# A causal convolution shared by ScalarE and VectorE: fifteen of 31 taps as products, added into a second sum, in a one-core Trainium2 kernel of a hybrid conv, SSM and MoE layer

## The chip, the cores and the metric

One core of a Trainium2 chip runs the whole program. The metric is device microseconds of one execution, the median of three runs. The engines are named PE (TensorE, matmuls), DVE (VectorE), ACT (ScalarE), POOL (GpSimd) and SP (SyncE, which here only issues DMAs). Each engine runs its own instructions in program order and waits on semaphores.

## The reference, cut to what matters

One layer over 256 tokens of width 2048, all in float32:

```
mod = silu(c) @ W_ada + b_ada                       # shift1, scale1, gate1, shift2, scale2, gate2
p   = modulate(rms_norm(x)) @ W_in                  # conv value, conv gate, ssm in, ssm gate: 1024 columns each
z   = value * sigmoid(gate)
z   = causal depthwise conv, 31 taps, over 1024 channels, + bias
conv = silu(layer_norm(z));   ssm = S5 diagonal SSM of the other group, gelu, gated
x   = x + gate1 * (concat(rms_norm(conv), rms_norm(ssm)) @ W_out)
x   = x + gate2 * moe(modulate(rms_norm(x)))        # 32 experts, top 2 of 8 in the best of 4 groups
return rms_norm(x)
```

The changed part is the convolution: for channel c and token t, z[t, c] = bias[c] + the sum over 31 taps j of w[j, c] * z_in[t + j - 30, c].

## The kernel before

Channels lie on the 128 partitions, tokens along the free dimension, so 1024 conv channels are eight tiles of 128x256, in two halves of four (`conv[:, 4 * h:4 * h + 4, :]`). Weights stream through a ring of 12 units of 1 MB; SP issues each load when the unit that had its place is consumed.

The stage around the change consists of 25 steps, numbered 3 to 27. In each step PE works through one to three ada units (L828, a part of `c @ W_ada`) and one unit of `W_in` (L845, `chunk_unit`). Four steps make a chunk of 512 columns, which PE builds up in two PSUM banks, 0 and 1. ACT copies a finished chunk out at the end of the chunk's fourth step (`keep_chunk`, L1462), and the next chunk's first matmul waits until its bank is copied (`chunk_stored`). Chunks 0 to 6 are conv gate and value of the second half, gate and value of the first half, the second half of the SSM's input, and the two halves of the SSM's output gate.

Each step has three slots, 3g (ahead of the `W_in` unit), 3g + 1 (in its middle) and 3g + 2 (behind it). In them stand small jobs by a table of slot numbers: `drive` (L876: PE puts the SSM's input into banks 4 to 7), `read` (L892, L895: PE reads the states of one of eight quads of channel groups back, into bank 3, with a skip diagonal that POOL prepares) and `channel_sum` (L863: PE sums over channels for the norms). ACT serves a read with a Gelu (L1466), sum 0 with a copy, a wait for `centred` and a Square (L1476, L1478), sums 1 and 2 with a Sqrt (L1482). ACT goes through the same steps in the same order: `ada_copy` (L1449, where a part of the ada product ends, steps 16, 22 and 27), the jobs of the slots, `keep_chunk`.

DVE's order is written out by hand: for quads 0 to 3 `quad_in` (L1919 to L1924, out of the drive's banks) and `quad_out` (the scans L1937, ending with the states, L1951); then `convolve(1, 0)` and `convolve(0, 1)`, each with the product of value and gate (L1959), the first tap with the bias (L1971) and 30 multiply-adds for each of four tiles (L1975); then `add_tiles(conv)` (L1984), and quads 4 to 7 in between `centre`, `scale_conv` and `norm_conv`, which wait for sums 0, 1 and 2. Reads 6 and 7 and sum 3, for the last quads, stand between PE's first output units (`out_units`, L990, `last_quads`). The output stage ends with L1006, and the expert stage (L1208, L1245, L1257) follows, four experts to a job, whose weights pass through the same ring.

Of the kernel before, what the change touches and what calls it, by code (L numbers as in the profile page):

```python
# [24 lines left out]
ALU = mybir.AluOpType  # L25
ACT = mybir.ActivationFunctionType
# [7 lines left out]
T = 256  # L34
# [3 lines left out]
CT_ = CH // P  # L38
TAPS = 31
# [54 lines left out]
PART_END = [next(g for g in range(STEPS_B) if ADA_FIRST[g + 1] >= KD * (n + 1)) for n in range(3)]  # L94


DRIVE_AT = [9, 11, 17, 25, 60, 68, 75, 82]
READ_AT = [16, 22, 29, 35, 74, 80]
SUM_AT = [66, 73, 81]


def side_jobs(slot):
# [27 lines left out]
def trunk(nc, a, out):  # L130

    ctx = ExitStack()
    with ctx:
# [3 lines left out]
        def sem(name):  # L137
            return ctx.enter_context(nc.semaphore(name))
# [3 lines left out]
        KB = 256  # L142
        arena = sb("arena", [P, 122 * KB])

        def at(kb, words, parts=P):
            o = int(kb * KB)
            return arena[0:parts, o:o + words]
# [22 lines left out]
        bdiag = at(114, 8 * KB).rearrange("p (c r g h) -> p c r g h", c=2, r=PAIRS, g=2)  # L170

        conv = at(16, 8 * KB).rearrange("p (c t) -> p c t", c=CT_)
        sq = at(56, 8 * KB).rearrange("p (c t) -> p c t", c=CT_)
        stat = at(114, 2 * T).rearrange("p (n t) -> p n t", n=2)
        mean_w = at(116, P)
# [170 lines left out]
        states_ready = sem("states_ready")  # L346
        skip_ready = sem("skip_diagonal_ready")
        conv_step = sem("conv_step")
        gated = sem("ssm_gated")
        squares = sem("squares_ready")  # L350
        reduced = sem("tiles_added")
# [333 lines left out]
        def _(pe):  # L685
# [194 lines left out]
            def read(q, sums_kept):  # L880

                if q:
                    pe.wait_ge(side_stored, q)
                else:
                    pe.wait_ge(chunk_stored, 2)
                if sums_kept:
                    pe.wait_ge(sum_kept, sums_kept)
                pe.wait_ge(states_ready, q + 1)
                pe.wait_ge(skip_ready, q + 1)
                b = q % 2  # L890

                mm(ps[:, 3, 0:T], skip[:, :], uT[:, q, :], start=True, stop=False, skip_group_check=True)  # L892
                for c, w, x in ((0, 0, 0), (0, 1, 1), (1, 0, 1), (1, 1, 0)):
                    for r in range(4):
                        last = mm(ps[32 * r:32 * r + 32, 3, 0:T], readT[:, c, q, 32 * r:32 * r + 32],  # L895
                                  rot[:, b, w, r, x * T:(x + 1) * T], start=False,
                                  stop=(c == 1 and w == 1), skip_group_check=True)
                last.then_inc(side_done, 1)
# [172 lines left out]

            def last_quads(m, kk):

                if (m, kk) == (1, 1):
                    read(6, 3)
                if (m, kk) == (3, 1):
                    read(7, 3)
                if (m, kk) == (5, 0):
                    channel_sum(3)

            out_units(range(8), last_quads)
# [244 lines left out]
        def _(act):  # L1326
# [115 lines left out]
            def ada_copy(n):  # L1442

                act.wait_ge(ada_done, 8 + n + 1)
                if n:
                    act.wait_ge(columns_ready, n)
                else:
                    act.wait_ge(col_done, 8)
                nc.scalar.copy(modrow[:, :], ps[:, 2 if n < 3 else 3, :]).then_inc(ada_copied, 1)  # L1449
# [14 lines left out]
            def keep_read_out(q):  # L1464
                act.wait_ge(side_done, q + 1)
                A(uT[:, q, :], ps[:, 3, 0:T], ACT.Gelu_apprx_tanh).then_inc(side_stored, 1)  # L1466

            def side(slot):
                for job, q in side_jobs(slot):
                    if job == "read":  # L1470
                        keep_read_out(q)
                    if job == "sum":
# [10 lines left out]
                        if q == 1:  # L1483
# [4 lines left out]
                            act.wait_ge(swished, CT_)  # L1488
                            A(sq, conv, ACT.Square).then_inc(squares, 1)

            for g in range(FIRST_STEP, STEPS_B):
                if g in PART_END:
                    ada_copy(PART_END.index(g))
                side(3 * g)
                side(3 * g + 1)
                if g % 4 == 3:
                    keep_chunk(g // 4)
                side(3 * g + 2)
                if g == 25:
                    act.wait_ge(parts_ready, 1)  # L1500
                    act.dma_start(col(gate_dram[0]), mod[:, 2, :]).then_inc(gate_stored, 16)
            keep_read_out(6)
            keep_read_out(7)
            act.wait_ge(gate_stored, 16)
            act.dma_start(gate1, gate_dram[0:1, :].to_broadcast([P, D])).then_inc(gate_landed, 16)
# [271 lines left out]
        def _(dve):  # L1777
            V = nc.vector
# [183 lines left out]
            def convolve(h, turn):  # L1962

                z_tiles(h, turn)
                for j in range(TAPS):
                    for i in range(4):
                        c = 4 * h + i
                        done = 4 * (TAPS * turn + j) + i
                        z = zT[:, c, j:j + T]
                        if j == 0:  # L1970
                            ins = V.tensor_scalar(conv[:, c, :], z, cwT[:, c, 0:1], cwT[:, c, TAPS:TAPS + 1],  # L1971
                                                  ALU.mult, ALU.add)
                        else:
                            dve.wait_ge(conv_step, done - 3)
                            ins = V.scalar_tensor_tensor(conv[:, c, :], z, cwT[:, c, j:j + 1], conv[:, c, :],  # L1975
                                                         ALU.mult, ALU.add)
                        ins.then_inc(conv_step, 1)

            def over_tiles(v):
                return v.unsqueeze(1).to_broadcast([P, CT_, T])  # L1980
# [31 lines left out]
            convolve(1, 0)  # L2012
            convolve(0, 1)
            dve.wait_ge(sum_consts, 1)
            dve.wait_ge(conv_step, CT_ * TAPS)
            add_tiles(conv)
            quad_in(4)
            centre()
# [326 lines left out]
```

## Time and profile before

| | |
|---|---|
| median of 3 runs | 1472.71 us (1469.9 to 1472.87) |
| profiled execution | 1473.02 us |
| its span, first to last instruction | 1471.1 us |
| PE, DVE, ACT, POOL busy | 1345.1, 538.8, 166.3, 108.7 us |
| HBM read | 562.62 MB |
| granted PE clock, mean | 0.978 |

The first 140 us are set-up and the first columns of modulation, the steps 3 to 27 run from about 150 to 391 us, the output stage to 537, the experts to the end. A bracket at the end of a timeline row tells how long the engine stood idle ahead of it and what released it.

### The profile page before, as it was taken

How to read it: one execution, taken by the hardware profiler on the slowest of the kernel's cores; microseconds unless marked ns; L12 is line 12 of the kernel's file. 1: busy time of each engine (PE TensorE's matmuls, PEld its weight loads, DVE VectorE, ACT ScalarE, POOL GpSimd, SP SyncE). 2: the span in 40 equal slices, each digit the busy share in tenths (PEclk: the TensorE clock that was granted, in tenths of full speed). 3: DMA queues.
4: the chain of work that ended last, by engine and by line, in shares of the span. 5: the costliest groups of instructions: out<-in, count | busy, mean ns of one | idle time of the engine just before them, and what ended most of it. 6: DMA issues, size and time to landing. Idle time of an engine off the chain costs nothing.

```text
span 1471.1 us, 19330 instructions
## 1 busy us (share of the span) xinstructions
PE 1345.1 (91%) x8088; PEld 614.4 (42%) x8088; DVE 538.8 (37%) x953; ACT 166.3 (11%) x276; POOL 108.7 (7%) x112
## 2 busy tenths in 40 slices
PE   5999999999999989999899899899799899889986
PEld 2766777666544443333333333333233333333321
DVE  4241999999968530111121021021021112112104
ACT  3041100003212240000000000010010000000001
POOL 1000007401100035000000000000000000000000
PEclk9799999999999999999999999999999999999999
DMA  9999866999759789999999999999999999999994
GB/s 345 346 386 397 305 213 250 362 401 381 290 195 364 316 368 413 431 426 428 428 428 428 429 429 429 428 429 429 428 428 428 429 429 429 429 429 429 427 425 194
DMA packets 84942, 565.42 MB, mean 384 GB/s; under 512 B 7736, under 2 KB 7920, under 8 KB 49760
## 3 DMA queue, kind: packets, MB, share of 16 engines
q1 hardware_dynamic: 82848, 561.35, 93.5%
q10 hardware_dynamic: 2048, 3.43, 0.6%
q8 instruction: 32, 0.52, 0.1%
q14 instruction: 14, 0.11, 0.0%
HBM read 562.62 MB, written 2.13 MB: 384 GB/s over the span
## 4 chain that ended last, share of the span: by engine, by line
PE 53%; DMA 23%; PEld 9%; issue 6%; DVE 6%; SPq 2%; PEldq 1%; ACT 1%; DVEq 0%; ACTq 0%
PE ps L1245 16%; PE ps L1208 16%; DMA ring<-in_exp_w_down 10%; PEld ps L845 7%; DMA ring<-in_exp_w_gate 6%; DMA ring<-in_exp_w_up 5%; PE ps L990 4%; PE ps L1163 4%; PE ps L1257 3%; PE ps L845 2%; PE ps L744 2%; DVE arena L1937 2%; PE ps L689 2%; PE ps L705 1%; PE ps L1006 1%
## 5 line engine op out<-in xcount | busy, mean ns | idle before, releaser
L1208 PE MATMUL ps<-ring,arena 128*64 128x512 f32 x1984 | 459.9, 605 | 48.1 <-DMA ring<-in_exp_w_up 34.1
L1208 PEld LDWEIGHTS ps<-ring,arena 128*64 128x64 f32 x1984 | 152.7, 139 | 327.7 <-issue 326.8
L1245 PE MATMUL ps<-ring,arena 128*32 128x512 f32 x2048 | 247.2, 608 | 26.4 <-DMA ring<-in_exp_w_down 19.3
L845 PE MATMUL ps<-arena,ring 128*128 128x256 f32 x896 | 201.6, 382 | 0.3 <-issue 0.3
L845 PEld LDWEIGHTS ps<-arena,ring 128*128 128x128 f32 x896 | 168.0, 190 | 41.3 <-issue 19.6
L1245 PEld LDWEIGHTS ps<-ring,arena 128*32 128x32 f32 x2048 | 58.5, 110 | 177.7 <-issue 176.0
L2223 DVE TENSOR_TENSOR arena<-arena,ps 128x512 f32<-128x512 f32 x64 | 41.0, 684 | 206.5 <-PE ps L1257 206.4
L2198 DVE TENSOR_SCALAR arena<-ps,mod 128x256 f32<-128x256 f32 x56 | 30.4, 544 | 195.0 <-PE ps L1163 195.0
L2212 DVE TENSOR_TENSOR arena<-arena,ps 128x512 f32<-128x512 f32 x16 | 11.0, 687 | 234.1 <-PEq L1214 231.7
L1975 DVE SCALAR_TENSOR_TENSOR arena<-arena 128x256 f32<-128x256 f32 x240 | 96.0, 477 | 0.0
L990 PE MATMUL ps<-ring,arena 128*128 128x512 f32 x192 | 83.8, 594 | 1.3 <-ACT arena L1462 1.3
L1684 POOL TENSOR_SCALAR skip<-ident,vT 128x128 f32<-128x128 f32 x8 | 47.1, 5889 | 289.1 <-PE ps L895 289.1
L2205 DVE TENSOR_TENSOR arena<-ps,arena 128x512 f32<-128x512 f32 x64 | 44.3, 692 | 65.9 <-PEq L1251 65.9
L1163 PEld LDWEIGHTS ps<-arena 128*64 128x64 f32 x896 | 47.8, 136 | 46.9 <-issue 46.1
L1163 PE MATMUL ps<-arena 128*64 128x128 f32 x896 | 61.3, 279 | 4.1 <-issue 4.1
L1257 PE MATMUL ps<-arena 64*128 64x512 f32 x256 | 63.0, 613 | 0.3 <-issue 0.3
L1596 ACT ACTIVATE arena<-ps,mod 128x256 f32<-128x256 f32 x56 | 31.6, 564 | 219.2 <-PE ps L1163 219.2
L990 PEld LDWEIGHTS ps<-ring,arena 128*128 128x128 f32 x192 | 36.1, 190 | 45.6 <-issue 45.5
L705 PE MATMUL ps<-ring,ccol 128*32 128x512 f32 x256 | 37.9, 724 | 16.4 <-DMA ring<-in_w_ada 16.4
L1607 ACT COPY arena<-ps 128x512 f32<-128x512 f32 x16 | 9.4, 585 | 384.7 <-PE ps L689 384.7
L828 PE MATMUL ps<-ring,ccol 128*32 128x512 f32 x384 | 46.5, 597 | 1.4 <-ACT modrow L1449 0.8
L689 PEld LDWEIGHTS ps<-ident,arena 128*128 128x128 f32 (+3 forms) x258 | 31.1, 177 | 35.1 <-issue 32.4
(278 smaller groups left out, 819.6 us busy)
## 6 DMA issues: line engine op xcount, KB each, us to landing
ring<-in_exp_w_down SPq DMA_DIRECT2D x60, 2048.0 KB, 17.1
ring<-in_exp_w_gate SPq DMA_DIRECT2D x59, 2048.0 KB, 15.2
ring<-in_exp_w_up SPq DMA_DIRECT2D x59, 2048.0 KB, 16.3
ring<-in_w_ada SPq DMA_DIRECT2D x96, 1024.0 KB, 10.8
ring<-in_w_in SPq DMA_DIRECT2D x32, 1024.0 KB, 11.2
ring<-in_w_out SPq DMA_DIRECT2D x16, 1024.0 KB, 7.8
ring<-in_exp_w_gate SPq DMA_DIRECT2D x8, 1024.0 KB, 8.0
ring<-in_exp_w_down SPq DMA_DIRECT2D x8, 1024.0 KB, 17.3
```

What stands on the lines that cost most here:

```text
L689: return nc.tensor.transpose(dst, src, ident[0:k, 0:k])
L705: last = mm(ps[32 * j:32 * j + 32, bank, :], ccol[:, k:k + 1].to_broadcast([P, 32]), ring[:, s, j * N:(j + 1) * N], start=(i == 0), stop=( ...
L828: last = mm(ps[32 * j:32 * j + 32, 2, :], ccol[:, k:k + 1].to_broadcast([P, 32]), ring[:, s, j * N:(j + 1) * N], start=(k == 0), stop=(k = ...
L845: last = mm(ps[:, j // 2, (j % 2) * T:(j % 2 + 1) * T], ring[:, s, kk * N + j * P:kk * N + (j + 1) * P], hT[:, k, :], start=(k == 0 and j ...
L990: last = mm(ps[:, OUT_BANKS[c][t], :], src[:, k0 + kk, t * P:(t + 1) * P], ring[:, s, kk * N:(kk + 1) * N], start=first, stop=end, skip_gr ...
L1163: last = mm(dst[:, :, :, t, :], x1p[:, t, k, half], chosen[:, :, t, :, :], start=True, stop=True, skip_group_check=True)
L1208: last = mm(ps[64 * x:64 * x + 64, stage, :], xT[:, k, slot:slot + SLOTS], unit[:, kk * N:(kk + 1) * N], start=(k == 0), stop=(k == KD - 1 ...
L1245: last = mm(ps[dst:dst + 32, 2 + n, :], hidT[pr][:, u, src:src + 32], job_unit(m, x, False)[:, n * N:(n + 1) * N], start=(u == 0), stop=(u ...
L1257: last = mm(ps[:, bank + t, :], wpickT[rows, pr, :], yexp[pr][rows, n, :], start=(pr == 0), stop=(pr == 1), skip_group_check=True)
L1684: gp_.tensor_scalar(skip[:, :], ident[:, :], vT[:, 4, q:q + 1], None, ALU.mult).then_inc(skip_ready, 1)
L1975: ins = V.scalar_tensor_tensor(conv[:, c, :], z, cwT[:, c, j:j + 1], conv[:, c, :], ALU.mult, ALU.add)
L2205: V.tensor_tensor(yexp[pr][:, n, :], ps[:, 2 + n, :], gate2[:, n * N:(n + 1) * N], ALU.mult).then_inc(down_stored, 1)
```

## The change

VectorE keeps taps 0 to 15 as multiply-adds into `conv`. ScalarE multiplies taps 16 to 30, each with four instructions of 128x256 (Identity, with the tap's weight as scale), into `tap_sum` (tap 16) and three tiles of buffer `taps` in turn. VectorE adds each of the last 14 products to `tap_sum` with one instruction over four tiles, and at a half's end joins `tap_sum` to `conv`. The slots of reads, drives and sums change; read 6 moves into the steps, read 7 and sum 3 to earlier output units.

```diff
-DRIVE_AT = [9, 11, 17, 25, 60, 68, 75, 82]
-READ_AT = [16, 22, 29, 35, 74, 80]
-SUM_AT = [66, 73, 81]
+DRIVE_AT = [9, 11, 17, 25, 63, 69, 76, 80]
+READ_AT = [16, 22, 29, 35, 75, 79, 83]
+SUM_AT = [64, 72, 77]
+DVE_TAPS, ACT_TAPS = range(0, 16), range(16, TAPS)
+ADDED = len(ACT_TAPS) - 1
...
+        tap_sum = at(66, 4 * KB).rearrange("p (c t) -> p c t", c=4)
+        taps = [at(70 + 4 * i, 4 * KB).rearrange("p (c t) -> p c t", c=4) for i in range(3)]
...
             def last_quads(m, kk):
 
-                if (m, kk) == (1, 1):
-                    read(6, 3)
-                if (m, kk) == (3, 1):
+                if (m, kk) == (2, 1):
                     read(7, 3)
-                if (m, kk) == (5, 0):
+                if (m, kk) == (3, 2):
                     channel_sum(3)
...
+            def conv_taps(h, turn):
+
+                act.wait_ge(z_ready, turn + 1)
+                if turn:
+                    act.wait_ge(taps_joined, turn)
+                else:
+                    act.wait_ge(side_done, 3)
+                for m, j in enumerate(ACT_TAPS):
+                    dst = taps[(m - 1) % 3] if m else tap_sum
+                    if turn and 1 <= m <= 3:
+                        act.wait_ge(tap_added, turn * ADDED)
+                    if m > 3:
+                        act.wait_ge(tap_added, turn * ADDED + m - 3)
+                    for i in range(4):
+                        c = 4 * h + i
+                        A(dst[:, i, :], zT[:, c, j:j + T], ACT.Identity, scale=cwT[:, c, j:j + 1]).then_inc(tap_ready, 1)
+
             for g in range(FIRST_STEP, STEPS_B):
                 if g in PART_END:
                     ada_copy(PART_END.index(g))
+                if g == 12:
+                    conv_taps(1, 0)
+                if g == 16:
+                    conv_taps(0, 1)
                 side(3 * g)
                 side(3 * g + 1)
                 if g % 4 == 3:
...
-            keep_read_out(6)
             keep_read_out(7)
...
                 z_tiles(h, turn)
-                for j in range(TAPS):
+
+                def own_tap(j):
+
                     for i in range(4):
                         c = 4 * h + i
-                        done = 4 * (TAPS * turn + j) + i
+                        done = 4 * (len(DVE_TAPS) * turn + j) + i
...
+                def add_tap(m):
+
+                    dve.wait_ge(tap_ready, 4 * (len(ACT_TAPS) * turn + m + 2))
+                    if m:
+                        dve.wait_ge(tap_added, ADDED * turn + m)
+                    V.tensor_tensor(tap_sum, tap_sum, taps[m % 3], ALU.add).then_inc(tap_added, 1)
+
+                for j in range(8):
+                    own_tap(j)
+                for m in range(ADDED):
+                    add_tap(m)
+                    if 8 + m < len(DVE_TAPS):
+                        own_tap(8 + m)
+                dve.wait_ge(tap_added, ADDED * (turn + 1))
+                dve.wait_ge(conv_step, 4 * len(DVE_TAPS) * (turn + 1))
+                half = conv[:, 4 * h:4 * h + 4, :]
+                V.tensor_tensor(half, half, tap_sum, ALU.add).then_inc(taps_joined, 1)
...
-            dve.wait_ge(conv_step, CT_ * TAPS)
+            dve.wait_ge(taps_joined, 2)
```

On ACT, from read 3's Gelu (step 11) to the Square that sum 0 asks for, this stood before (L1462 is `keep_chunk`, L1449 `ada_copy`, `ps` the PSUM banks, `modrow` the ada copy's row):

```order
L1466 ACTIVATE arena<-ps 128x256
L1462 ACTIVATE arena<-ps 128x512 x2
L1449 COPY modrow<-ps 128x512
L1462 ACTIVATE arena<-ps 128x512 x2
L1449 COPY modrow<-ps 128x512
L1476 COPY arena<-ps 128x256
L1478 ACTIVATE arena<-arena 128x2048
```

And this stands there now (L1467 is `keep_chunk`, L1454 `ada_copy`, L1511 the products, L1481 and L1483 the copy and the Square of sum 0):

```order
L1471 ACTIVATE arena<-ps 128x256
L1511 ACTIVATE arena<-arena 128x256 x60
L1467 ACTIVATE arena<-ps 128x512 x2
L1454 COPY modrow<-ps 128x512
L1511 ACTIVATE arena<-arena 128x256 x60
L1467 ACTIVATE arena<-ps 128x512 x2
L1481 COPY arena<-ps 128x256
L1483 ACTIVATE arena<-arena 128x2048
L1454 COPY modrow<-ps 128x512
```

Sixty products stand ahead of each of the copies of chunks 3 and 4, and sum 0's copy and Square have moved ahead of the second ada copy.

On PE, from step 20's ada units to step 22's chunk, this stood before (L876 is a drive, L863 a sum, step 22's ada units are the last L828 here):

```order
L828 MATMUL ps<-ring,ccol 32x512 x12
L876 MATMUL ps<-arena 128x256 x8
L845 MATMUL ps<-arena,ring 128x256 x16
L828 MATMUL ps<-ring,ccol 32x512 x12
L845 MATMUL ps<-arena,ring 128x256 x16
L828 MATMUL ps<-ring,ccol 32x512 x12
L863 MATMUL ps<-arena 128x256
L845 MATMUL ps<-arena,ring 128x256 x16
```

And this stands there now (L835 is an ada unit, L852 the chunk, L883 the drive, L870 the sum):

```order
L835 MATMUL ps<-ring,ccol 32x512 x12
L852 MATMUL ps<-arena,ring 128x256 x16
L835 MATMUL ps<-ring,ccol 32x512 x12
L883 MATMUL ps<-arena 128x256 x8
L852 MATMUL ps<-arena,ring 128x256 x8
L870 MATMUL ps<-arena 128x256
L852 MATMUL ps<-arena,ring 128x256 x8
L835 MATMUL ps<-ring,ccol 32x512 x12
L852 MATMUL ps<-arena,ring 128x256 x16
```

Drive 4 has moved behind chunk 5's first step, and sum 0 from behind step 22's ada units into the middle of step 21's chunk.

## Rows read from the trace of the kernel before

**Rows 1.** The page: busy tenths of TensorE in 40 slices.
```profile
PE   5999999999999989999899899899799899889986
```
**Rows 2.** Waits of PE, 300 to 425 us: total, times, longest, us.
```profile
PE ps L892 <- DVE arena L1951: 2.4, 1, 2.4
PE ps L990 <- ACT arena L1462: 1.3, 1, 1.3
PE ps L828 <- ACT modrow L1449: 0.8, 1, 0.8
PE ps L863 <- issue: 0.4, 1, 0.4
```
**Rows 3.** Stretches: length, busy us of PE, PEld, DVE, ACT, POOL; clock, DMA share, GB/s.
```profile
500.00:510.00 10.00, 9.77 (x32) 4.16 (x31) 1.39 (x2) 0.87 (x3) 2.97 (x7) 1.00 0.44 188
```
**Rows 4.** Waits of SP's queue, 290 to 620 us: total, times, longest.
```profile
SPq L596 <- PE ps L1006: 25.8, 4, 16.3
```
**Rows 5.** Timeline of DVE, convolution: start, us for all, what, count.
```profile
219.41 1.23 DVE L1959 TENSOR_TENSOR arena<-arena 128x1024 f32<-128x1024 f32 x1
220.67 1.38 DVE L1971 TENSOR_SCALAR arena<-arena 128x256 f32<-128x256 f32 x4
221.97 47.60 DVE L1975 SCALAR_TENSOR_TENSOR arena<-arena 128x256 f32<-128x256 f32 x120
...
272.78 48.40 DVE L1975 SCALAR_TENSOR_TENSOR arena<-arena 128x256 f32<-128x256 f32 x120
321.28 3.79 DVE L1984 TENSOR_REDUCE arena<-arena 128x256 f32<-128x2048 f32 x1
```
**Rows 6.** Groups by form on ACT, 130 to 560 us: busy us, mean ns, idle before.
```profile
L1462 ACT ACTIVATE arena<-ps 128x512 f32<-128x512 f32 x14 | 7.6, 595 | 96.6 <-PEq L850 96.6
...
L1486 ACT ACTIVATE arena<-arena,vT 128x256 f32<-128x256 f32 x8 | 4.0, 587 | 8.8 <-DVE arena L2000 8.8
...
L1466 ACT ACTIVATE arena<-ps 128x256 f32<-128x256 f32 x8 | 3.1, 384 | 92.2 <-PE ps L895 92.2
...
L1478 ACT ACTIVATE arena<-arena 128x2048 f32<-128x2048 f32 x1 | 1.9, 1910 | 8.2 <-DVE arena L1989 8.2
...
L1482 ACT ACTIVATE arena<-ps,arena 128x256 f32<-128x256 f32 x2 | 0.9, 474 | 4.6 <-PE ps L863 4.5
```
**Rows 7.** Timeline of ACT: read 3's Gelu, and chunk 4's copy.
```profile
229.60 0.38 ACT L1466 ACTIVATE arena<-ps 128x256 f32<-128x256 f32 x1 [0.39 <-PE ps L895]
...
300.79 1.09 ACT L1462 ACTIVATE arena<-ps 128x512 f32<-128x512 f32 x2 [35.41 <-PEq L850]
```
**Rows 8.** Timeline of PE: step 20, and the reads among the output units.
```profile
300.81 2.78 PE L828 MATMUL ps<-ring,ccol 128*32 128x512 f32 x24
...
304.60 7.17 PE L845 MATMUL ps<-arena,ring 128*128 128x256 f32 x32
...
401.32 0.67 PE L892 MATMUL ps<-arena,skip 128*128 128x256 f32 x2
401.92 1.93 PE L895 MATMUL ps<-arena 128*32 128x256 f32 x32
403.79 14.00 PE L990 MATMUL ps<-ring,arena 128*128 128x512 f32 x32
420.14 1.16 PE L892 MATMUL ps<-arena,skip 128*128 128x256 f32 x2 [2.35 <-DVE arena L1951]
421.24 3.07 PE L895 MATMUL ps<-arena 128*32 128x256 f32 x32
```
**Rows 9.** Stretch behind read 7's wait, columns as in rows 3.
```profile
420.00:422.00 2.00, 1.86 (x10) 0.87 (x14) 0.00 (x0) 0.00 (x0) 0.00 (x0) 0.55 0.00 0
```
**Rows 10.** Timeline of DVE: quad_in(4), centre, and the last states.
```profile
324.99 2.27 DVE L1919 TENSOR_TENSOR arena<-ps,arena 128x2048 f32<-128x2048 f32 x1
...
332.15 2.29 DVE L1989 TENSOR_TENSOR arena<-arena 128x2048 f32<-128x2048 f32 x1
...
417.60 2.29 DVE L1951 TENSOR_TENSOR arena<-arena 128x2048 f32<-128x2048 f32 x1
```

More of the change, by code:

```diff
@@ L348, in trunk @@
         conv_step = sem("conv_step")
+        tap_ready = sem("conv_tap_product_ready")
+        tap_added = sem("conv_tap_product_added")
+        taps_joined = sem("conv_tap_sum_joined")
         gated = sem("ssm_gated")
```

## The prediction, made before the changed kernel was run

> **What bounds the kernel now.** I read the page's slices first: TensorE is at nine tenths in nearly every slice [rows 1]. That share says little, so I went to the waits of TensorE between 300 and 425 us, where the changed stage lies. It hardly waits: 2.4 us for VectorE's L1951 ahead of read 7, 1.3 us for the last chunk copy, 0.8 us for an ada copy, and a gap of 0.4 ahead of sum 2 [rows 2]. So in this stage the end is set by TensorE's own row, and VectorE, although full, costs only where one of these waits stands. The DMA does not take up a delay either: at 500 to 510 us it is busy at 0.44, and SP's queue waits 25.8 us there for TensorE's last output units L1006 [rows 3, 4]. From there the expert weights stream without a pause. A microsecond lost by TensorE before 500 us is therefore lost at the end, and one gained is gained. The question is what the change does to TensorE's waits.
>
> **What VectorE saves.** Before, one half's 30 multiply-adds of four tiles run from 221.97 for 47.60 us, 120 instructions at 0.397, and the second half's at 0.403 [rows 5]. The change takes 60 of these from each half (23.8 us) and adds 14 additions and one join over four tiles. The nearest row is the product of value and gate, L1959, also two SBUF tensors of 128x1024: 1.23 us, with the next start 1.26 later [rows 5]. 15 x 1.26 = 18.9, so a half saves 4.9 us if VectorE never waits for a product. This gain lies off the path except at read 7.
>
> **What a product costs on ScalarE.** No row shows Identity from SBUF with a scale pointer. I build it. From PSUM without pointers 256 columns take 384 ns and 512 take 595, so 0.824 ns a column; Square of 2048 columns from SBUF takes 1910, so 256 from SBUF take 1910 - 1792 x 0.824 = 433. One pointer adds 90 (Sqrt with a bias pointer 474 against 384). In a row they overlap: eight Silus of 587 take 4.0 us, 87 ns less each. That gives 0.44 us, 1.76 for a tap [rows 6]. Bounds: 0.30 (384 less the overlap, no pointer) and 0.587 (the Silu with two pointers, no overlap). The Trainium skill ("ScalarE: Activation LUTs", section What ACT_TABLE_LOAD costs) gives 186 ns + 0.833 a column + 93 a pointer and 93 of overlap, an estimate of 0.40 here; the rows' source in SBUF costs some 40 more; by the page the sum below is about 0.5 us smaller.
>
> **How the two engines pace each other.** ScalarE's first products wait behind read 3's Gelu, which ends at 229.98 [rows 7]; VectorE has its first eight taps done at 221.97 + 28 x 0.397 = 233.1, and the second product comes at 233.5. Then eight steps of addition and own tap, 1.26 + 1.59 = 2.85 each, to 256.3; ScalarE is faster than a step and is held by its four tiles of buffer. From there VectorE has only additions (1.26), ScalarE needs 1.76, so its last three products, which start after the ninth addition (257.6), end at 262.9; addition, join and the second product of value and gate take it to 266.7, and its first taps to 268.1 (before: 272.78 [rows 5]). Second half: 1.4 + 11.2 for eight taps, 22.8 for eight steps, 1.26, then 3 x 1.76: ScalarE is done at **308.7**.
>
> **Where it hits TensorE.** ScalarE runs in program order, and conv_taps(0, 1) stands ahead of the copy of chunk 4, which before started at 300.79, as soon as TensorE had finished [rows 7]. Now it starts at 308.7, and its first bank takes 0.6. TensorE has its three ada units of step 20 done at 300.81 + 2.78 = 303.6 [rows 8]; drive 4, which stood there, has moved to slot 63. Then chunk 5 overwrites bank 0 and waits until 309.3: **+5.7 us**, where before there was no wait. Queued behind it on TensorE are drive 4, both first sums, everything. With the ends of the product's price, ScalarE is done at 306.5 to 313.3, and the wait is 3.5 to 10.3.
>
> After the 2.35 us wait at read 7 the granted clock was 0.55 in the next 2 us [rows 9], close to the lower of its two levels (1.2 GHz instead of 2.4): read 7 took 1.16 + 3.07 us, read 6 0.67 + 1.93 [rows 8], 1.6 more. A wait of 5.7 should do the same: **+1.6** (0 to 1.6).
>
> **The second new wait.** Sum 0 moves from slot 66 to 64. On ScalarE it brings a wait for centre and a Square of 1.91 [rows 6] ahead of ada_copy(1), which the first ada unit of the next part waits for in step 22. From the end of drive 4 VectorE needs quad_in, 7.16, and centre, 2.29 [rows 10], then Square 1.91 and the copy 0.6: 12.3 with the signals. TensorE needs only a chunk (7.1), a sum (256 columns like L892, 0.6 to the next start) and two of three ada units (1.9) [rows 8]: 9.6. Wait 2.7 instead of 0.8 [rows 2]: **+1.9** (VectorE is free by then, as add_tiles(conv) ends near 315 and drive 4 near 322). It is longer than the 2.35 that brought the lower clock: **+1.6** (0 to 1.6).
>
> **What goes.** Read 6 now stands between the last chunk and the output units, so the 1.3 us for the last chunk copy are covered by it. Read 7's wait: VectorE's row from quad_in(4) to the last state takes 324.99 to 419.89, 94.9 us [rows 10]. It gains a wait of about 4.9 for sum 1, which TensorE reaches only after step 23's drive and chunk, so the last state stands about 100 us behind drive 4. TensorE's old row from chunk 5, 304.60, to where it began to wait for read 7, 417.8, is 113.2; take off chunk 5 and an ada group, now ahead of drive 4 (9.9), one output unit (7.0, half of the 14.00 row), the old waits (2.5), and add the second new wait with its clock (4.3): 98.1 [rows 8]. Wait 1.0 to 1.9 (bounds 0 to 2.5, for the old and new places of the sums) instead of 2.4; I take 1.0, and no lower clock: -2.4 - 1.6 + 1.0 - 1.3 = -4.3, and -0.4 for the gap ahead of sum 2, which goes with its place [rows 2]. Sums, drives and reads are else the same instructions at other places. More waits of ScalarE's new row: ada_copy(0) stays at about 264.8, and the copy of chunk 3 ends 0.9 later, at 263.8, behind nothing that waits. POOL's skip diagonals stand between the reads as before. SP passes nothing new: its queue waits for TensorE's units and for read 7 as before.
>
> **Sum.** 5.7 + 1.6 + 1.9 + 1.6 - 4.3 - 0.4 = +6.1 us. The profiled execution took 1473.02 us (span 1471.1 and 1.9 around it), 0.3 over the median of 1472.71. 1473.02 + 6.1 = **1479.1 us**. Lowest by the bounds: 3.5 + 0 + 1.9 + 0 - 5.3 - 0.4 = -0.3; highest 10.3 + 1.6 + 1.9 + 1.6 - 2.8 - 0.4 + 1.6 (read 7 at the lower clock after all) = 13.8.
>
> **Rivals.**
> - *Faster.* TensorE never waits for ScalarE: it is free of conv_taps(0, 1) by 303.0 and the Square does not hold ada_copy(1). Then only what goes counts, with read 7's wait gone whole, -5.7 at most, 1467.3. For it: VectorE is lighter by up to 9.8 us. Against: the eleventh addition alone, for which the last product waits, ends near 306 by rows 5. It decides at a ScalarE that is done 5.7 us earlier than worked out. 0.07.
> - *Small loss that is none.* Product at its lower bound and no lower clock: 1473 to 1475.6. 0.11.
> - *The delay is taken up.* Weights that landed during the wait let the DMA get ahead. Against: rows 3 and 4, since buffers are full when TensorE is late. About 1473. 0.06.
> - *More.* Products at 0.587, or the two engines slow each other in SBUF: 10.3 instead of 5.7 and the rest as before, 1484. No row has both engines at SBUF for long. 0.13.
> - *ScalarE is the wrong engine.* If a multiplication took three times VectorE's 0.397, 60 products would take 71 us in a half, ScalarE would end near 375, and the time would be 1546. The Silu at 587 ns with two pointers speaks against it. 0.01. The Trainium skill's rule to multiply on VectorE ("ScalarE: Activation LUTs", section Rules for kernel authors; up to about three times, in bf16) points that way; this tile is f32, and rows 5 and 6 put the two engines close together.
>
> **How the numbers follow.** Forecast 0.62. A measurement here can tell 0.2%, 2.9 us, from no change: above 1475.6 lie the forecast, more and the last, 0.76; within, 0.17; faster 0.07. The range, 1474 to 1485, leaves out the faster case, about half of those near 1473, and the top of the more case.
>
> **What would show it.** In the new trace TensorE's chunk row of step 20 should start near 309 and name ScalarE's chunk copy as what ended 5 to 6 us of idle time, with a granted clock near 0.5 behind it; the ada row of step 22 should wait nearly 3 us for the ada copy; read 7 should wait about 1 us. Products should run at 0.44, additions at 1.26. I am wrong if the chunk copy of step 19 comes before 304, if it comes after 314, or if the expert stage ends earlier than TensorE's delay says.

## The result, and the profile after

| | before | changed |
|---|---|---|
| median, measured side by side (20 runs each) | 1470.35 us | 1476.74 us |
| ratio, 95% interval | | 1.0041 [1.0032, 1.005] |
| profiled execution, its span | 1473.02, 1471.1 us | 1477.09, 1474.7 us |
| PE, DVE, ACT busy | 1345.1, 538.8, 166.3 us | 1344.9, 528.1, 217.3 us |

The change makes the kernel 0.41% slower, about 6 us; forecast were +6.1. VectorE lost 10.7 us of work, ScalarE gained 51.0, TensorE's is the same.

The two profiled executions can't be laid over one another by their clocks on the wall: the set-up ends with the first step's ada row, and that row starts at 141.62 us before and at 138.28 after, though the change touches nothing ahead of it. (The steps begin with it, somewhat before the 150 us named above.) I therefore count from that row to the transpose of the first ab row (the 32x32 transpose among the output units), once for each kernel, and call this **the stage**:

```profile
141.62 1.07 PE L828 MATMUL ps<-ring,ccol 128*32 128x512 f32 x8 [0.26 <-issue]
...
457.66 0.24 PE L689 MATMUL ps<-ident,arena 32*128 32x32 f32 x1
```

```profile
138.28 1.06 PE L835 MATMUL ps<-ring,ccol 128*32 128x512 f32 x8 [0.26 <-issue]
...
458.95 0.24 PE L696 MATMUL ps<-ident,arena 32*128 32x32 f32 x1
```

The first fence is TensorE's timeline of the kernel before, the second that of the changed kernel (start, us, line, operation, count, and in brackets the idle time ahead with what released it). The stage takes 316.0 us before and 320.7 after: **+4.6**. From its end to the first expert matmul it is 80.2 and 80.5, and from there to the end of the span 933.2 and 935.2. No edit stands in those last 2 us, and in the kernels below this stretch takes 932.8 to 934.3; I count them as a difference between two executions, which is not shown. In every changed kernel of this document the ratio gives 0.3 to 2.0 us more than the stage has grown over 316.0 (here 6.0 against 4.6); where this rest lies was not found.

TensorE's waits in the changed kernel between 300 and 425 us (line, what it waited for, total, times, longest) answer [rows 2]:

```profile
PE ps L852 <- ACT arena L1467: 4.2, 1, 4.2
PE ps L835 <- ACT modrow L1454: 2.6, 1, 2.6
PE ps L899 <- DVE arena L1976: 1.7, 2, 1.0
PE ps L870 <- issue: 0.3, 1, 0.3
```

The first row is new: TensorE's chunk row (L852) waits for ScalarE's chunk copy (L1467). The second was 0.8. Read 7's wait has shrunk from 2.4 and is now divided between reads 6 and 7; the 1.3 us for the last chunk copy are gone. The places, in TensorE's timeline of the changed kernel, answer [rows 8]:

```profile
297.47 2.78 PE L835 MATMUL ps<-ring,ccol 128*32 128x512 f32 x24
304.45 8.56 PE L852 MATMUL ps<-arena,ring 128*128 128x256 f32 x32 [4.20 <-ACT arena L1467]
...
328.79 1.06 PE L835 MATMUL ps<-ring,ccol 128*32 128x512 f32 x8 [2.61 <-ACT modrow L1454]
329.79 7.17 PE L852 MATMUL ps<-arena,ring 128*128 128x256 f32 x32
...
397.30 0.67 PE L899 MATMUL ps<-arena,skip 128*128 128x256 f32 x2 [1.03 <-DVE arena L1976]
...
416.12 0.67 PE L899 MATMUL ps<-arena,skip 128*128 128x256 f32 x2 [0.64 <-DVE arena L1976]
```

The chunk behind the first wait took 8.56 us, where one at full clock takes 7.17; the chunk behind the second took 7.17. What ScalarE did meanwhile, from its timeline (L1511 are the products, L1467 the chunk copy, L1483 sum 0's Square, L1454 the ada copy):

```profile
226.54 9.68 ACT L1511 ACTIVATE arena<-arena 128x256 f32<-128x256 f32 x24
236.59 1.71 ACT L1511 ACTIVATE arena<-arena 128x256 f32<-128x256 f32 x4 [0.38 <-DVE arena L2011]
...
277.17 1.71 ACT L1511 ACTIVATE arena<-arena 128x256 f32<-128x256 f32 x4 [8.72 <-DVE arena L2011]
...
298.93 4.90 ACT L1511 ACTIVATE arena<-arena 128x256 f32<-128x256 f32 x12 [1.01 <-DVE arena L2011]
303.74 1.05 ACT L1467 ACTIVATE arena<-ps 128x512 f32<-128x512 f32 x2
...
326.36 1.91 ACT L1483 ACTIVATE arena<-arena 128x2048 f32<-128x2048 f32 x1 [5.07 <-DVE arena L2034]
328.17 0.57 ACT L1454 COPY modrow<-ps 128x512 f32<-128x512 f32 x1
```

24 products in a row take 9.68 us, 0.403 each. ScalarE is not short of time: in the second half it waits 8.72 us for the first addition, which frees a tile, and then 1 us for each of the next ones. It runs in VectorE's step, is done at 303.83, and only then comes to the copy that TensorE has needed since 300.25.

VectorE, in its timeline of the changed kernel, answers [rows 5, 10] (L2002 own taps, L2011 additions, L2022 the join, L1944 `quad_in(4)`):

```profile
218.63 11.17 DVE L2002 SCALAR_TENSOR_TENSOR arena<-arena 128x256 f32<-128x256 f32 x28
229.86 1.25 DVE L2011 TENSOR_TENSOR arena<-arena 128x1024 f32<-128x1024 f32 x1
...
305.58 1.23 DVE L2022 TENSOR_TENSOR arena<-arena 128x1024 f32<-128x1024 f32 x1
...
316.86 2.29 DVE L1944 TENSOR_TENSOR arena<-ps,arena 128x2048 f32<-128x2048 f32 x1 [6.27 <-PE ps L883]
```

The conv, from the first product of value and gate to the join's end, takes 306.81 - 216.07 = 90.7 us; before it was 321.18 - 219.41 = 101.8. VectorE gains 11 us, and its waits between 300 and 425 us tell where most of them go: 6.3 us for drive 4, and 3.3 us for the root behind sum 1, where before only 0.6 us of waits stood ahead of the last states.

```profile
DVE arena L1944 <- PE ps L883: 6.3, 1, 6.3
...
DVE arena L2044 <- ACT arena L1487: 3.3, 1, 3.3
```

### The profile page after: what moved, and what is told of

Same layout as the page of the kernel before. It is cut to its first block, busy times and chain, and to the rows that moved or that the text cites. A ratio compares the mean times of both kernels' runs of the same rounds, so it can differ in the third digit from the quotient of the medians.

```text
span 1474.7 us, 19390 instructions
## 1 busy us (share of the span) xinstructions
PE 1344.9 (91%) x8088; PEld 613.6 (42%) x8088; DVE 528.1 (36%) x863; ACT 217.3 (15%) x397; POOL 74.4 (5%) x112
## 3 DMA queue, kind: packets, MB, share of 16 engines
q10 hardware_dynamic: 2048, 3.43, 0.6%
## 4 chain that ended last, share of the span: by engine, by line
PE 58%; DMA 23%; DVE 11%; issue 4%; PEld 2%; ACT 1%; PEldq 1%; SPq 1%; ACTq 0%; DVEq 0%
PE ps L1250 16%; PE ps L1213 15%; DMA ring<-in_exp_w_down 10%; DMA ring<-in_exp_w_gate 8%; PE ps L852 7%; DMA ring<-in_exp_w_up 5%; PE ps L997 5%; PE ps L1168 4%; PE ps L1262 3%; DVE arena L2002 2%; DVE arena L2011 2%; PE ps L751 2%; PE ps L696 1%; DVE arena L1962 1%; PE ps L835 1%
## 5 line engine op out<-in xcount | busy, mean ns | idle before, releaser
L852 PE MATMUL ps<-arena,ring 128*128 128x256 f32 x896 | 203.3, 384 | 4.6 <-ACT arena L1467 4.2
L852 PEld LDWEIGHTS ps<-arena,ring 128*128 128x128 f32 x896 | 168.9, 191 | 46.9 <-issue 24.8
L1511 ACT ACTIVATE arena<-arena 128x256 f32<-128x256 f32 x120 | 49.9, 495 | 23.3 <-DVE arena L2011 23.3
L835 PE MATMUL ps<-ring,ccol 128*32 128x512 f32 x384 | 46.5, 598 | 3.3 <-ACT modrow L1454 2.6
L2002 DVE SCALAR_TENSOR_TENSOR arena<-arena 128x256 f32<-128x256 f32 x120 | 49.0, 474 | 0.0
```

The source lines that it names most:

```text
L835: last = mm(ps[32 * j:32 * j + 32, 2, :], ccol[:, k:k + 1].to_broadcast([P, 32]), ring[:, s, j * N:(j + 1) * N], start=(k == 0), stop=(k = ...
L852: last = mm(ps[:, j // 2, (j % 2) * T:(j % 2 + 1) * T], ring[:, s, kk * N + j * P:kk * N + (j + 1) * P], hT[:, k, :], start=(k == 0 and j ...
L1511: A(dst[:, i, :], zT[:, c, j:j + T], ACT.Identity, scale=cwT[:, c, j:j + 1]).then_inc(tap_ready, 1)
```

## The experiments

The theory: the loss is two copies that TensorE needs and that stand behind other work in ScalarE's program order; what VectorE saves does not reach the end. Rivals: ScalarE's extra work as such, contention of both engines in SBUF, the new slots, or a delay that the weights' stream takes up. All kernels were timed against the kernel before on the same chip. Stage times are from their profiled executions; before has 316.0, changed 320.7.

**Seven product tiles in place of three (e2_seven_buffers).**

```diff
-        taps = [at(70 + 4 * i, 4 * KB).rearrange("p (c t) -> p c t", c=4) for i in range(3)]
+        taps = [at(70 + 4 * i, 4 * KB).rearrange("p (c t) -> p c t", c=4) for i in range(7)]
...
-                    if m > 3:
-                        act.wait_ge(tap_added, turn * ADDED + m - 3)
+                    if m > 7:
+                        act.wait_ge(tap_added, turn * ADDED + m - 7)
```

> The changed kernel with seven product tiles instead of three, so that ScalarE runs ahead of VectorE and is free of conv_taps(0, 1) near 286 instead of 303.7. Theory (TensorE's wait for chunk 4's copy, 4.2 us and 1.4 at the lower clock, passes to the end one for one): the wait of step 20 is gone, step 22's 2.6 stays, and the kernel is 5.6 us faster than the changed one, 0 to 1 us slower than before. Rival (the loss arises after the convolution, or is absorbed and made up elsewhere): the wait goes, but the time stays 4 to 6 us over before.

Measured: 1.0011 [0.9997, 1.0025], 1471.51 us; stage 316.7, 3.9 under the changed kernel. The wait for the chunk copy is gone from TensorE's rows, the wait for the ada copy stays:

```profile
322.97 1.06 PE L835 MATMUL ps<-ring,ccol 128*32 128x512 f32 x8 [2.61 <-ACT modrow L1454]
323.96 8.86 PE L852 MATMUL ps<-arena,ring 128*128 128x256 f32 x32
```

ScalarE does the same 120 products here, so it is not its work that costs, only when it is done. The gain is smaller than 4.2 + 1.4 because the chunk behind the other wait now runs at a lower clock (8.86 in place of 7.17).

**The ada copy ahead of the wait for the centred conv (e3_ada_first).**

```diff
                             nc.scalar.copy(stat[:, 0, :], ps[:, 3, 0:T]).then_inc(sum_kept, 1)
+                            ada_copy(1)
                             act.wait_ge(centred, 1)
...
-                if g in PART_END:
+                if g in PART_END and g != PART_END[1]:
```

> The changed kernel, but ScalarE copies the second ada part between sum 0's copy and the wait for centre, instead of behind the Square. Theory: step 22's wait falls from 2.6 to the 0.8 of before, the rest stays; 1.9 us faster than the changed kernel, so 4 to 4.5 us over before. Rival (this wait is covered by VectorE, on whose sums the later reads hang): reads 6 and 7 wait 1.9 longer and nothing is gained, 6.4 us over before.

Measured: 1.0021 [1.0008, 1.0035], 1473.24 us, some 3 us over before where 4 to 4.5 were expected; stage 318.9, 1.8 under the changed kernel. The wait in step 22 is 0.8 again, that for the chunk copy stays at 4.2. Its 1.8 us are the wait's difference (2.61 - 0.75); there was no lower clock behind it to win back.

**Both of these edits (e4_both).**

> Both edits together: seven product tiles, and the ada copy ahead of the wait for centre. Theory: 5.6 + 1.9 less than the changed kernel, 1 us under before (0.999). Rival: the same as with seven tiles alone, since the reads then wait for VectorE.

Measured: 0.9989 [0.9975, 1.0002], 1468.48 us; stage 313.2, 2.9 under before. Of TensorE's waits between 300 and 425 us there remain:

```profile
PE ps L899 <- DVE arena L1977: 1.7, 2, 1.0
PE ps L835 <- ACT modrow L1454: 0.8, 1, 0.8
PE ps L870 <- issue: 0.3, 1, 0.3
```

Two edits of order and buffers turn the loss of 0.4% into a time that can't be told from that of the kernel before. The stage is 7.5 us shorter than the changed kernel's, which is the first wait with its low clock and what the second had grown by (4.2 + 1.4 + 1.9). So the two copies were the loss, all of it; the rest of the change is worth 2.9 us in the stage.

**Three tiles, but the chunk copy in the middle of the products (e8_copy_between).** The ada copy stays ahead, as in e3_ada_first, and `keep_chunk(4)` goes between the second half's products 12 and 13:

```diff
                 for m, j in enumerate(ACT_TAPS):
+                    if turn and m == 12:
+                        keep_chunk(4)
...
-                if g % 4 == 3:
+                if g % 4 == 3 and g != 19:
                     keep_chunk(g // 4)
```

> The divided conv with its three product buffers and the ada copy put ahead (as in e3_ada_first), and the copy of the fourth chunk's banks put between the second half's products 12 and 13 instead of behind all sixty: ScalarE does the same work with the same buffers, only in another order. If the loss is ScalarE's program order, the wait of 4.2 us in step 20 and the low clock behind it vanish, and the time is that of e4_both: 0.9975 to 1.0005 of the kernel before, some 4 us under e3_ada_first. If it is the three buffers or the amount of ScalarE's work, a wait of 3 to 4 us stays in step 20, or comes back one drive later, and the time stays near e3_ada_first, 1.002 of the kernel before. The products behind the copy may come 1 us later and VectorE's join with them, which has room behind it until drive 4.

Measured: 0.9984 [0.9969, 0.9998], 1468.26 us; stage 313.2, as with both edits. In ScalarE's timeline the copy stands before the last twelve instructions:

```profile
297.07 1.09 ACT L1467 ACTIVATE arena<-ps 128x512 f32<-128x512 f32 x2 [1.01 <-DVE arena L2014]
298.04 4.89 ACT L1514 ACTIVATE arena<-arena 128x256 f32<-128x256 f32 x12
```

Same work, same buffers, another place in one engine's order: the stage is 5.7 us shorter than in e3_ada_first, where TensorE waited 4.18 for this copy and lost 1.46 at the low clock behind it (8.63 for 7.17); both are gone. The seven tiles helped only since they let ScalarE run ahead and reach the copy early.

**A later copy (e6_late_copy).** To the kernel with seven tiles four Squares of 2048 columns are added ahead of chunk 4's copy, written to unused space:

```diff
+                if g == 19:
+                    act.wait_ge(chunk_done, 7)
+                    act.wait_ge(states_ready, 4)
+                    for _i in range(4):
+                        A(at(32, 2048), at(24, 2048), ACT.Square).then_inc(filled, 1)
+                        act.wait_ge(filled, _i + 1)
```

> The kernel with seven product tiles and four Squares of 2048 columns into unused space on ScalarE between the end of chunk 4 and its copy, some 7.7 us: the late copy alone, without products beside it. Theory (one for one): TensorE waits 5.5 us in step 20, 1.4 more at the lower clock, and the time is 6.9 us over the kernel with seven tiles alone, since drive 4 and all of VectorE's later work hang behind it. Rival (a wait there is taken up by the DMA later): under 3 us over it.

Measured: 1.0067 [1.0041, 1.0092], 1480.3 us, against 1.0011 without the Squares, so some 8 us more; stage 325.0, 8.3 over the kernel with seven tiles. TensorE's timeline:

```profile
308.18 9.71 PE L853 MATMUL ps<-arena,ring 128*128 128x256 f32 x32 [5.70 <-ACT arena L1468]
...
333.68 1.82 PE L836 MATMUL ps<-ring,ccol 128*32 128x512 f32 x8 [2.61 <-ACT modrow L1455]
```

The wait of 5.70 and 2.54 of low clock (9.71 less 7.17) are 8.2 us. From the stage's end to the end of the span it takes 1013.8 us, the kernel before 1013.4. So a delay of TensorE here passes to the end, and the weights' stream takes nothing of it up that these rows could show.

**The old slots with the divided conv (e1_old_slots).** `DRIVE_AT`, `READ_AT`, `SUM_AT` and the last reads' places as before, everything else as changed:

```diff
-DRIVE_AT = [9, 11, 17, 25, 63, 69, 76, 80]
-READ_AT = [16, 22, 29, 35, 75, 79, 83]
-SUM_AT = [64, 72, 77]
+DRIVE_AT = [9, 11, 17, 25, 60, 68, 75, 82]
+READ_AT = [16, 22, 29, 35, 74, 80]
+SUM_AT = [66, 73, 81]
```

> The changed kernel's divided convolution with the slots of before (drive 4 at 60, sum 0 at 66, read 6 among the output units). Theory: TensorE waits 4 to 5 us for chunk 4's copy, now at drive 4, 1.4 more at the lower clock; the ada copy waits only 0.8; VectorE is held up at centre by the late sum 0 until it has no lead left; read 7's wait and its lower clock (4.0) are gone since TensorE comes later. Sum 1.5 to 2.5 us over before. Rival (the engines slow each other, or the division itself costs later on): 5 us or more over before.

Measured: 1.0043 [1.0026, 1.0059], 1476.54 us, stage 321.7: as slow as the changed kernel. The theory's number missed, and the time alone is the rival's. But TensorE's rows place the stage's 5.7 us: 4.10 of wait for the chunk copy, 1.6 of low clock behind it (2.09 for 1.15 and 7.79 for 7.17), and the rest as in the kernel before. I had thought that the old slots would keep the chunk copy's delay but lose read 7's wait to VectorE's lead. TensorE's timeline:

```profile
306.37 2.09 PE L883 MATMUL ps<-arena 32*128 32x256 f32 x16 [4.10 <-ACT arena L1469]
...
424.50 0.67 PE L899 MATMUL ps<-arena,skip 128*128 128x256 f32 x2 [2.36 <-DVE arena L1979]
425.10 3.08 PE L902 MATMUL ps<-arena 128*32 128x256 f32 x32
```

Read 7 waits 2.36 us with the low clock behind it, as before [rows 8], although VectorE ended its conv 11 us earlier. VectorE's waits between 300 and 430 us say why:

```profile
DVE arena L2037 <- ACT arena L1483: 11.2, 1, 11.2
DVE arena L2052 <- ACT arena L1489: 5.5, 1, 5.5
```

It waits 11.2 us at `centre` for sum 0, which TensorE reaches by its own row. VectorE's lead ends at each sum. So the new slots are worth having only as far as they bring the sums earlier, and the lighter conv by itself brings TensorE nothing.

**Both edits, and slots that use the lead (e5_both_new_slots).** Drives at 60, 68, 75, 80, reads at 74, 78, 83, sums at 63, 71, 77.

> Both edits, and slots fitted to them: drive 4 back at slot 60, sums at 63, 71 and 77, drives 5 to 7 at 68, 75 and 80, reads 4 to 6 at 74, 78 and 83. VectorE then meets drive 4 when its sum over the channels ends (310) instead of waiting 6 us for it. Theory: none of the waits of TensorE between 300 and 425 us is left but the 0.8 of the ada copy, and the 5.6 us that the kernel before loses there come back: 0.996 of before, 1464 to 1466 us. Rival: the added waits only move to reads 6 and 7 and the time is that of the two edits without the slots.

Measured: 0.999 [0.9977, 1.0003], 1468.72 us; stage 312.6, 0.6 under that of both edits alone. The theory had wanted 0.996; this is the rival's side, since reads 6 and 7 still wait 0.99 and 0.64 us for VectorE's states.

**More taps on ScalarE.** 22 (e7_22_taps) and 18 (e9_18_taps) in place of 15, on top of the last kernel. VectorE's order goes with them: with 22 it makes five own taps first and then one behind every fifth addition, with 18 eight first and then one behind every third.

```diff
-DVE_TAPS, ACT_TAPS = range(0, 16), range(16, TAPS)
+DVE_TAPS, ACT_TAPS = range(0, 9), range(9, TAPS)
```

```diff
-DVE_TAPS, ACT_TAPS = range(0, 16), range(16, TAPS)
+DVE_TAPS, ACT_TAPS = range(0, 13), range(13, TAPS)
```

> As e5_both_new_slots, but ScalarE multiplies 22 taps instead of 15 and VectorE's own taps are 9 instead of 16. What e5_both_new_slots has left is 0.99 and 0.64 us of waits of TensorE at reads 6 and 7 for VectorE's states. Seven taps fewer of 4 x 0.40 us on VectorE against seven more additions of 1.26 us: 2.4 us a half less for VectorE, if ScalarE keeps up; ScalarE's 88 products of 0.40 us are 35.4 us a half. If VectorE's conv is what limits the reads, both waits vanish and the time is 1 to 2 us under e5_both_new_slots, 0.997 to 0.9985 of the kernel before. If ScalarE now ends the conv, later than VectorE did, the second half's join comes as late as before or later, the waits at reads 6 and 7 stay or grow, and the time is that of e5_both_new_slots or up to 3 us over it.

> As e7_22_taps with 18 taps on ScalarE: 8 of VectorE's own 13 taps first, as in e5_both_new_slots, so that it does not run dry while the first products are made, and 72 products of 0.40 us a half, 29 us, so that ScalarE is done before VectorE. VectorE's row a half: 13 x 1.6 + 17 x 1.26 + 1.26 = 43.5 us against 16 x 1.6 + 14 x 1.26 + 1.26 = 44.5 in e5_both_new_slots. Theory (TensorE's waits at reads 6 and 7 are the conv's end handed down VectorE's row): the conv ends 2 us earlier counted from the first step's ada row, both waits (0.99 and 0.64 us) vanish, TensorE reaches the transposes of the ab rows 311 us after that row instead of 312.5, and the time is 0.997 to 0.9985 of the kernel before. Rival (something behind the conv on VectorE, its waits for the sums, sets the reads): the conv ends 2 us earlier, VectorE waits the longer for TensorE's sums or drives, the waits at the reads stay within 0.3 us of what they are, and the time is that of e5_both_new_slots, 0.999.

Measured with 22: 1.0008 [0.9993, 1.0023], stage 316.0, the rival's side. VectorE runs out of own taps while the first products are made, and ScalarE's second half ends too late for chunk 4's copy; from VectorE's and from TensorE's waits:

```profile
DVE arena L2012 <- ACT arena L1512: 6.3, 5, 4.8
```

```profile
PE ps L883 <- ACT arena L1467: 1.5, 1, 1.5
PE ps L870 <- issue: 1.5, 2, 1.1
PE ps L852 <- ACT arena L1467: 1.0, 1, 1.0
```

Measured with 18: 0.9982 [0.9968, 0.9996], 1468.06 us, stage 312.6, the reads' waits 0.99 and 0.65 as with 15. The conv's end came no earlier, 168.7 us behind the first ada row against 168.5. From its first addition to the join the second half took 29.48 us against 29.65, so three taps exchanged save 0.2 and not the 1 us a half that I had expected: additions in a row take 1.29 to 1.31 each, where one between own taps takes 1.22. In the first half two waits for products (0.7) more than ate it up, 30.03 against 29.69. So this kernel could not tell what holds the reads; the next could.

**Three taps left out (e10_three_taps_less),** also on top of the kernel with both edits and new slots.

```diff
-DVE_TAPS, ACT_TAPS = range(0, 16), range(16, TAPS)
+DVE_TAPS, ACT_TAPS = range(0, 13), range(16, TAPS)
```

> As e5_both_new_slots, with taps 13 to 15 of the 31 left out altogether, so that VectorE's row is 12 multiply-adds a half shorter (3 x 1.5 = 4.5 us, the conv's end 9 us earlier counted from the first step's ada row) and ScalarE's row and all else stay. It asks what holds reads 6 and 7, for which TensorE still waits 0.99 and 0.64 us. If the conv's end is handed down VectorE's row, both waits vanish, and the transposes of the ab rows come 311 us after that row instead of 312.5 (0.9975 to 0.998 of the kernel before). If sum 1 ties VectorE to TensorE's row (VectorE already waits 0.99 us there for the square root behind that sum), the 9 us are waited away: 9 to 10 us of VectorE's waits for TensorE or ScalarE between drive 4 and sum 1, the reads' waits as they are within 0.2 us, 312.3 to 312.7 us, 0.999 of the kernel before.

Measured: 0.9985 [0.9971, 0.9998], 1468.39 us; stage 312.5, unchanged to 0.1 us. TensorE's waits for VectorE are as they were, and VectorE's waits hold what it saved:

```profile
PE ps L899 <- DVE arena L1977: 1.6, 2, 1.0
```

```profile
DVE arena L2045 <- ACT arena L1488: 5.7, 1, 5.7
...
DVE arena L1985 <- ACT arena L1467: 3.1, 1, 3.1
...
DVE arena L1945 <- PE ps L883: 0.7, 1, 0.7
```

The wait for the root behind sum 1 (L2045) grew from 1.0 to 5.7; another 3.1 us go into a new wait for chunk 3's copy, 0.7 into drive 4. What VectorE is spared in the conv it waits away, and the reads behind sum 1 keep TensorE's time.

## Why the prediction was right, point by point

- **What a product costs, and the pace.** Forecast 0.44 us, measured 0.403. The 0.040 that I added for the source in SBUF wasn't there; the Trainium skill's formula ("ScalarE: Activation LUTs", section What ACT_TABLE_LOAD costs), by which my estimate was 0.40, was nearer than my rows. Steps of addition and own tap took 2.72 in place of 2.85: an addition takes 1.22, and the next starts 1.50 behind its end. Against that the second half's first tap took 2.82 for four instructions in place of the 1.38 that the first half's takes, which the forecast had taken for both (see the rivals).
- **The first wait** (+5.7): mechanism and place right, size 4.2. The faster pace of the last point took 16 steps x 0.13 and 0.8 in the last products of both halves away, and the second half's slow first tap put 1.4 back. By the forecast ScalarE was done 167.1 us behind the first ada row (308.7 - 141.6); it was 165.6 (303.83 - 138.28). The copy itself starts at 303.74 in this trace, which read as it stands is just before the 304 that I had named as a sign of being wrong; counted from the ada row it is 307.1 by the clock of the kernel before, inside the 304 to 314. That the delay passes to the end is shown by the later copy, that it is ScalarE's order by the copy put between products.
- **The lower clock behind it** (+1.6): 1.4, from 8.56 against 7.17. The granted clock in that stretch answers [rows 9] (length, busy time of each engine, clock, DMA share, GB/s):

```profile
304.00:306.00 2.00, 1.55 (x4) 1.31 (x5) 1.86 (x3) 0.79 (x2) 0.00 (x0) 0.50 1.03 427
```

- **The second wait** (2.7 for 0.8, +1.9): 2.61 for 0.75, right, and shown by the kernel with the ada copy put ahead, which is 1.8 faster in the stage.
- **The lower clock behind it** (+1.6): the term that failed, 0. The stretch behind the wait in the changed kernel, and the same in the kernel with seven tiles:

```profile
328.00:330.00 2.00, 1.21 (x9) 0.37 (x10) 1.83 (x8) 1.98 (x3) 0.00 (x0) 1.00 1.09 442
```

```profile
324.00:326.00 2.00, 2.00 (x10) 1.62 (x7) 2.00 (x6) 0.22 (x1) 0.00 (x0) 0.57 1.01 421
```

  The same wait of 2.61 us, once with full clock behind it and once with 0.57. I took the length of the wait as what decides ("longer than the 2.35 that brought the lower clock"); that alone does not.
- **What goes** (-4.3): reads 6 and 7 wait 1.03 and 0.64 in place of one wait of 2.35, the low clock of 1.6 and the 1.3 us for the last chunk copy are gone: -0.7 - 1.6 - 1.3 = -3.6. That read 6 would wait too the forecast did not see. Its reason for what remains was VectorE's row from drive 4; the runs with the old slots and with three taps left out show that this row is tied to TensorE's again at the sums.
- **The sum.** Measured terms: 4.2 + 1.4 + 1.9 + 0 - 3.6 - 0.1 (the gap ahead of a sum, 0.3 now) = +3.8 of the 4.6 us by which the stage grew; the other 0.8 is spread over TensorE's rows. From start to start, without the waits in brackets, the chunk rows take 1.8 longer (the low clock is 1.4 of it), the ada rows 0.3 and the sums 0.2, the reads 1.3 less (by the low clock alone it would be 1.6) and the output units 0.4 less. The medians differ by 6.4 us, the ratio gives 6.0, the stage of the one profiled pair 4.6. So the forecast of +6.1 fits the medians better than its terms fit the trace: there two losses were too large by 1.5 and 1.6, and what goes by 0.7. That it came out so close is luck: terms too high by 2.3 in all (6.1 against 3.8) met the 0.8 and the 1.4 outside of the stage that it did not have. Its 1479.1 in turn started from an execution of 1473.02, 2.7 over the median of the kernel before side by side.
- **Rivals.** That ScalarE is the wrong engine is out: a product of 0.403 stands beside VectorE's multiply-add of 0.399 (28 in 11.17). The faster case is out by the wait of 4.2, and a product at its lower bound of 0.30 by the 0.403. So is the slowing of ScalarE and VectorE by one another in SBUF: VectorE's own taps, partly beside products, ran at 0.399 and 0.404 (11.17 and 11.30 for 28), before at 0.397 and 0.403 [rows 5], and with 22 taps ScalarE's 88 products of a half took 35.2 us beside VectorE's row, 0.400 each. That the delay is taken up is out by the later copy, though the weights do not stream without a pause from 510 us on, as the forecast had it: in the kernel before the DMA's share is 0.73, 1.01, 0.85 and 0.77 in the four stretches of 10 us up to 550, and 1.00 from there to 600.

  The slow first tap of the second half (2.82 for 1.38) goes with GpSimd and not with the products. In the kernel before, where ScalarE has none, it was slow too, while GpSimd worked on an ada part from 271.24 on:

```profile
270.74 2.12 DVE L1971 TENSOR_SCALAR arena<-arena 128x256 f32<-128x256 f32 x4
```

  With three taps left out, GpSimd's sums for this part start at 259.80, as the tap ends; the tap then takes 1.38, and the 28 own taps behind it take 12.71 where the first half's take 11.16:

```profile
258.60 1.38 DVE L1999 TENSOR_SCALAR arena<-arena 128x256 f32<-128x256 f32 x4
259.90 12.71 DVE L2003 SCALAR_TENSOR_TENSOR arena<-arena 128x256 f32<-128x256 f32 x28
```

## What to carry to other kernels

Work given to an idle engine is put into that engine's order: before the move, list what stands behind it there and who waits for that, and place the short copies that another engine needs between the pieces of the long job. What a relieved engine saves counts only up to the next point at which it waits for the engine that bounds; if such points are close together (here each norm's sum), its whole saving can vanish in them, so move the points, or leave it. The faster kernels here that make all 31 taps, 0.9982 to 0.9990 of the time before, can't be told from one another by their intervals; what they gained on the changed kernel came from order and buffers, and nothing further from more taps on ScalarE.

## What the runs showed of the hardware

- Of waits of like length some have a lower clock behind them and some not: 2.35 us before, 2.61 with seven tiles and 2.61 behind the later copy do (1.6 to 1.7 us lost), 2.61 in the changed kernel does not, nor do those of 1.27 and 1.03. A longer wait with low clock ended some 25 us ahead both in the changed kernel (4.20) and in that with the later copy (5.70), and they differ all the same. What decides was not tried.
- ScalarE multiplies a 128x256 tile of float32 in SBUF by a scale of its own for each partition at 0.403 us in a row, as fast as VectorE's multiply-add (0.399 partly beside these products, 0.397 without any).
- VectorE and GpSimd slow each other here. Where GpSimd worked on an ada part, VectorE lost some 1.5 us, with products of ScalarE beside it (1.4 in the first tap, 0.1 in the own taps behind it) and without (0.7 and 0.8 in the kernel before). The other way round, GpSimd's 128x128 diagonal behind read 3 is recorded with 41.63 us beside VectorE's 120 multiply-adds of the kernel before, with 3.96 in the changed kernel, where VectorE's first row of own taps ends 3.5 us behind its start, and with 0.60 with 22 taps, where VectorE stands idle (GpSimd's spans are rough).
- The same set-up, which no edit touches, ended between 136.0 and 141.6 us in the profiled executions of all these kernels. The granted clock of the first 50 us goes with it: 1.00 in the four in which it ended first (136.0 to 136.7), 0.97 in the next three (138.1 to 138.6), 0.93 in two (140.0 and 140.3) and 0.90 in the last three (140.5 to 141.6). Traces of two runs are to be aligned at a row behind it, before their times are compared.
